# Input x loaded in eight pieces on alternating queues, the first convolution tile converted three strips later, the first norm's sums inside a strip

### What does this kernel compute?

```python
mem_n = rmsnorm(mem, mem_norm)                       # mem: 256 x 1024
mem_kv = mem_n @ w_mem_kv[i]                         # keys and values of the memory
h = rmsnorm(x, norm_mix[0])                          # x: 512 x 1024
proj = h @ a_w_in[0]
u, b_gate, c_gate, q_mem = jnp.split(proj, [768, 1536, 2304], axis=-1)
v = c_gate * u                                       # short convolution, kernel 3
y_tok = b_gate * (w[0] * shift(v, 2) + w[1] * shift(v, 1) + w[2] * v)
y_mem = mem_attention(q_mem, mk, mv)
x = x + concatenate([y_tok, y_mem]) @ a_w_out[0]
```

### What was edited?

The loads of x: before, four transfers of two tiles each, two on each queue, ScalarE's behind the gains. Now eight of one tile, odd ones on the sync engine's queue and even ones on ScalarE's, with x[0] ahead of the gains. The second half of strip 0's weights is still between the odd pieces on the sync queue, after x[1] and x[3]. Its conversion comes after operand 2 where it came after operand 1, and strip 1's conversion after operand 7 where it came after operand 5. The first convolution tile's y_hi moves from n = 5 to n = 8 on ScalarE, its y_lo from n = 5 to n = 9 on VectorE. The four small matmuls of the first norm's sums move from ahead of strip 3 to behind the fourth k of strip 3.

```diff
-    x_in = [sem(f"x_in{i}") for i in range(4)]
+    x_in = [sem(f"x_in{i}") for i in range(KT)]
...
             sp.dma_start(raw[:, 0, 0:mid], a["w8"][0][:, 0:mid]).then_inc(first_in, 16)
-            for j in (1, 3):
-                sp.dma_start(x[:, 2 * j:2 * j + 2, :], a["xT"][:, 2 * j:2 * j + 2, :]).then_inc(x_in[j], 16)
-                if j == 1:
+            for k in (1, 3, 5, 7):
+                sp.dma_start(x[:, k, :], a["xT"][:, k, :]).then_inc(x_in[k], 16)
+                if k == 3:
                     sp.dma_start(raw[:, 0, mid:KT * P], a["w8"][0][:, mid:KT * P]).then_inc(raw_in[0], 16)
...
+            act.dma_start(x[:, 0, :], a["xT"][:, 0, :]).then_inc(x_in[0], 16)
             act.dma_start(gains[:], a["gains"]).then_inc(gains_in, 16)
-            for j in (0, 2):
-                act.dma_start(x[:, 2 * j:2 * j + 2, :], a["xT"][:, 2 * j:2 * j + 2, :])\
-                    .then_inc(x_in[j], 16)
+            for k in (2, 4, 6):
+                act.dma_start(x[:, k, :], a["xT"][:, k, :]).then_inc(x_in[k], 16)
...
             for k in range(KT):
-                act.wait_ge(x_in[k // 2], 16)
+                act.wait_ge(x_in[k], 16)
                 operand(k, G_MIX0)
-                if k == 1:
+                if k == 2:
                     act.wait_ge(raw_in[0], 16)
                     act.activation(w_hi[:, 0, mid:KT * P], raw[:, 0, mid:KT * P], ACT.Copy)\
                         .then_inc(w_hi_ready, 1)
-                if k == 5:
-                    split(1, KT * P)
+            split(1, KT * P)
...
-                if kind == "b":
+                if kind == "b" and i:
                     conv_out(i)
+                if n == 8:
+                    conv_out(0)
...
             for k in range(KT):
                 operand(k, G_MIX0, k + 1)
-                if k == 1:
+                if k == 2:
                     dve.wait_ge(w_hi_ready, 1)
...
-                if k == 5:
-                    split(1, KT * P)
+            split(1, KT * P)
+
+            def conv_low(i):
+                dve.wait_ge(yc_hi_ready, i + 1)
+                dve.tensor_tensor(y_lo[:, i, :], y_s[:], y_hi[:, i, :].bitcast(F32), ALU.subtract)\
+                    .then_inc(yc_lo_ready, 1)
...
-                    dve.wait_ge(yc_hi_ready, i + 1)
-                    dve.tensor_tensor(y_lo[:, i, :], y_s[:], y_hi[:, i, :].bitcast(F32), ALU.subtract)\
-                        .then_inc(yc_lo_ready, 1)
+                    if i:
+                        conv_low(i)
...
                 if n == 9:
+                    conv_low(0)
                     dve.wait_ge(rstd_ready, 2)
...
-                if n == 3:
-                    sums(V_MIX0)
...
                     strip(n, a_hi, a_lo, bank_of(n), ready=(a_lo_ready, 0) if n == 0 else None,
-                          aside=(lambda at, n=n: mem_beside(0, n, at)) if n > N_CONV else None)
+                          aside=(lambda at, n=n: mem_beside(0, n, at)) if n > N_CONV
+                          else (lambda at: sums(V_MIX0) if at == 3 else None) if n == 3 else None)
```

### What does the profiler show before the change?

The page is one execution under the profiler, slowest core; times in us unless marked ns, Lnnn a source line. Parts: engine busy times, 40 slices in busy tenths (PEclk is TensorE's granted clock), DMA queues, the critical chain, the costliest instruction groups (busy, mean ns, idle before and its releaser), DMA issues.

```text
span 1670.6 us, 20561 instructions
## 1 busy us (share of the span) xinstructions
PE 1627.7 (97%) x7720; PEld 1297.5 (78%) x7720; DVE 867.3 (52%) x1170; ACT 571.7 (34%) x963; POOL 138.9 (8%) x123
## 2 busy tenths in 40 slices
PE   7999999999999999999999999999999999999997
PEld 5877778888888876677888888887677677778886
DVE  5566654444523456664444443336666656346443
ACT  5333332232222345543322332321345541233322
POOL 3100200000000100030000001123211101000001
PEclk9999999999999999999999999999999999999999
DMA  6322623222333321132232233251111110222331
GB/s 215 127 78 86 145 89 100 93 95 100 111 104 99 101 76 32 40 108 90 97 100 99 89 121 104 86 195 62 64 51 51 51 64 32 82 101 89 101 101 76
DMA packets 44621, 154.88 MB, mean 93 GB/s; under 512 B 5229, under 2 KB 9998, under 8 KB 44046
## 3 DMA queue, kind: packets, MB, share of 16 engines
q1 hardware_dynamic: 40594, 146.92, 26.1%
q10 hardware_dynamic: 3964, 7.11, 1.9%
HBM read 149.55 MB, written 4.45 MB: 92 GB/s over the span
## 4 chain that ended last, share of the span: by engine, by line
PE 56%; DVE 4%; issue 1%; ACT 1%; DVEq 0%; POOL 0%; ACTq 0%; POOLq 0%
PE ps L1743 15%; PE ps L1745 15%; PE ps L1744 15%; PE ps L2096 1%; PE ps L2110 1%; PE ps L2132 1%; PE ps L2156 1%; PE ps L2196 1%; PE ps L2195 1%; PE ps L2197 1%; DVE w_lo L1057 1%; ACT w_hi L683 1%; DVE windows L1435 1%; PE ps L1918 0%; PE ps L2044 0%
## 5 line engine op out<-in xcount | busy, mean ns | idle before, releaser
L1743 PE MATMUL ps<-a_hi,w_hi 128*128 128x512 f32 (+1 forms) x1368 | 545.9, 399 | 15.0 <-DVE a_lo L1062 8.9
L1745 PE MATMUL ps<-a_hi,w_lo 128*128 128x512 f32 (+1 forms) x1368 | 533.9, 390 | 0.0
L1744 PE MATMUL ps<-a_lo,w_hi 128*128 128x512 f32 (+1 forms) x1368 | 533.7, 390 | 0.0
L1057 DVE TENSOR_TENSOR w_lo<-raw,w_hi 128x1024 fp32r<-128x1024 f32 (+4 forms) x262 | 335.3, 1280 | 285.5 <-ACT w_hi L683 280.2
L683 ACT ACTIVATE w_hi<-raw 128x1024 fp32r<-128x1024 f32 (+4 forms) x262 | 274.6, 1048 | 307.6 <-PE ps L1745 277.3
L1743 PEld LDWEIGHTS ps<-a_hi,w_hi 128*128 128x128 f32 (+1 forms) x1368 | 256.6, 188 | 80.7 <-issue 17.0
L1745 PEld LDWEIGHTS ps<-a_hi,w_lo 128*128 128x128 f32 (+1 forms) x1368 | 256.5, 187 | 55.6
L1744 PEld LDWEIGHTS ps<-a_lo,w_hi 128*128 128x128 f32 (+1 forms) x1368 | 256.8, 188 | 53.0 <-issue 1.9
L1083 DVE TENSOR_TENSOR tmp<-ps,rstd 128x512 f32<-128x512 f32 x121 | 83.4, 691 | 160.2 <-PE ps L1745 150.0
L1743 PE MATMUL ps<-g_hi,w_hi 128*128 128x512 f32 x352 | 136.9, 389 | 0.0
L1744 PE MATMUL ps<-g_lo,w_hi 128*128 128x512 f32 x352 | 136.9, 389 | 0.0
(11 more groups left out here) (271 smaller groups left out, 1738.3 us busy)
## 6 DMA issues: line engine op xcount, KB each, us to landing
raw<-w SPq DMA_DIRECT2D x135, 512.0 KB, 3.4
raw<-w8b SPq DMA_DIRECT2D x70, 512.0 KB, 3.5
raw<-w_down SPq DMA_DIRECT2D x32, 704.0 KB, 4.0
w<-cmp_w SPq DMA_DIRECT2D x2, 2048.0 KB, 10.8
raw<-w_out_first SPq DMA_DIRECT2D x8, 320.0 KB, 2.9
rel_scratch<-table ACTq DMA_DIRECT2D x1, 2298.0 KB
raw<-w_nsa_o SPq DMA_DIRECT2D x8, 256.0 KB, 2.5
out<-o_t SPq DMA_DIRECT2D x4, 512.0 KB, 2.7
```

The costliest lines, as they stand in the source:

```text
L1057: dve.tensor_tensor(w_lo[:, slot, 0:w], raw[:, raw_slot, 0:w], w_hi[:, slot, 0:w].bitcast(F32), ALU.subtract).then_inc(w_lo_ready, 1)
L1743: pe.matmul(o, wh, a_h, start=start and at == 0, stop=False)
L1744: pe.matmul(o, wh, a_l, start=False, stop=False)
L1745: ins = pe.matmul(o, wl, a_h, start=False, stop=stop and at == kt - 1)
```

### What were the times without the change?

| what | us |
|---|---|
| median of 3 executions | 1674.92 (1672.32 to 1675.72) |
| the profiled execution, its own time | 1672.52 |
| its span in the trace | 1670.6 |
| TensorE matmuls busy | 1627.7 (97%) |
| VectorE busy | 867.3 (52%) |
| ScalarE busy | 571.7 (34%) |
| GpSimd busy | 138.9 (8%) |

### What was expected?

TensorE, busy 97% of the span, was taken as the bound, with gains only in its idle stretches near the start. Terms: -0.6 + 0.5 - 2.1 - 0.7 = -2.9 us, so 1672.0 us, range 1669.3 to 1674.6.

### What happened to the run time?

Run time stayed within half a per cent, down by 0.18%.

The changed kernel takes 1671.59 us, the median of 14 executions (1670.32 to 1674.17), the kernel before 1675.07 (1672.32 to 1677.35, 14 executions). The ratio is 0.9982, 95% interval 0.9975 to 0.9990, which is 3.0 us less (1.7 to 4.2). The profiled execution took 1671.56 us, its span is 1669.5 us.

A forecast was written before the change was run, and what follows sets the result against it.

The forecast's parts named there:

- the conversion of the first convolution tile: Convolution tile's conversion, ahead of strip 7's weight conversion on ScalarE: moving it removes TensorE's 2.07 us wait, -2.1 us.
- what is won early reaches the end: Whole kernel: every later wait hangs on strips being done, so time won in TensorE's early idle stretches should reach the end.
- The start: Loads of x and first squares: squares start 0.6 us earlier than 14.03, so strip 3 gains 0.6 us, not 2.
- Its mechanism: ScalarE waits for strip 0's second weight half, landing as before, one operand (0.66 us) further on; the squares' chain sets strip 3.
- The first matmul: TensorE's first matmul, at the start: moves from 8.86 to about 6.8 as x[0] alone lands earlier; that lead doesn't last.
- The sums: First norm's small matmuls, moved inside strip 3: they cost their own time there, +0.5 us.
- The memory norm's wait: TensorE's 0.92 us wait at 54.65: the memory's squares come earlier, so 0.7 us of it goes.

### Why was the prediction right in its sum, with three terms off?

The main cause of the outcome is the conversion of the first convolution tile. Before, ScalarE stood 2.62 us for y_s with the weight conversion of strip 7 behind it, and TensorE stood 2.07 us ahead of that strip. With the conversion moved alone, that wait is gone and the kernel took 1672.37 us where the kernel before took 1675.28, and 2.04 us less among executions with the same mean granted clock. The prediction had 2.1 us for it. That was right, and so was the claim that what is won early reaches the end.

The start was mis-sized: the prediction gave it 0.6 us, and the loads in eight pieces alone brought 1.27 at equal mean clock. Its mechanism held, that ScalarE waits for the second half of strip 0's weights and the chain of squares behind it sets strip 3. But that half landed earlier too: ScalarE took it up at 8.24 instead of 8.87 (8.07 to 8.60 in the four profiles with the new loads, 8.52 to 9.10 in the four with the old). Why it landed earlier no run shows. These 0.6 us and the 0.6 us of one operand more done by then make the squares' move from 14.03 to 12.80, and strip 3 moved with them, from 29.75 to 28.41.

The first matmul was foreseen at 6.8 and came at 7.51. For 6.8 the first operand would have had to start at about 5.15, as 1.65 us lie between the two in both kernels. But ScalarE issues its share of the loads itself, now five transfers where it issued three, and its first instruction behind them started at 3.38 instead of 2.15 (timeline of the kernel before):

```profile
2.15 1.28 ACT L742 ACT_TABLE_LOAD   x1 [2.15 <-issue]
```

So the conversion of strip 0's first half ended only at 5.40, and the gains, now issued behind x[0], held the first operand until 5.86. The later first matmul cost nothing, as what is behind hung on the squares.

The sums were mis-sized: +0.5 was predicted, taken from the busy time of four rows of the memory norm. But this norm has 512 tokens where the memory's has 256, and the trace has eight rows for its sums. They take 0.95 us, the strip's next matmul comes 0.81 us late, and at equal mean clock the sums cost 0.66 us when they alone are moved, 0.96 us by comparison of the changed kernel with one whose sums are back ahead of the strip. With them put back the kernel took 1670.88 us, the changed kernel 1671.59: this part of the change is a loss.

The memory norm's wait was the step that failed: the prediction had 0.7 of its 0.92 us go, with the memory's squares coming earlier, and the wait is 1.09 (1.10 with the conversion moved alone). The last squares stand behind the weight conversion of strip 8 on ScalarE, and that is released by a strip of TensorE (timeline of the kernel after, ScalarE, then GpSimd's additions):

```profile
49.81 1.06 ACT L683 ACTIVATE w_hi<-raw 128x1024 fp32r<-128x1024 f32 x1 [1.06 <-PE ps L1750]
50.77 0.71 ACT L692 ACTIVATE sq<-memx 128x256 f32<-128x256 f32 x2
```
```profile
51.25 2.34 POOL L590 TENSOR_TENSOR acc<-acc,sq 128x256 f32<-128x256 f32 x2 [0.39 <-ACT sq L692]
```

So the sums at 53.73 move with the strips and their wait stays. Before, GpSimd's own pace over six additions (6.90 us from 47.60) was the limit; taking it away brought the order of ScalarE's work forward as the next one.

The terms as measured (conversion -2.04, loads -1.27, sums +0.66 to +0.96) give -2.35 to -2.65; a fit over 125 executions with one price for each fall of TensorE's granted clock has -2.30 (plus or minus 0.23) for the whole change. The prediction's -2.9 is near that because its errors cancelled in part: the start 0.7 too small a gain, the sums 0.2 to 0.5 too small a cost, the memory norm's 0.7 not there at all. The rest of the measured 3.0 (by medians 3.5) agrees with TensorE's clock, which falls to half for over 3 us after some of its waits, in some executions: 0.86 falls an execution instead of 1.68, at 1.60 us each, is 1.3 us. The prediction did not think of it, so that its number came as close as it did is in part luck. Why the falls are fewer is open. Over all kernels with the convolution's conversion moved there are 35 falls in 41 executions, over those without it 144 in 84; yet filling strip 7's wait with dummy matmuls in the kernel before left them at 1.67, plus or minus 0.6 (and the time at a ratio of 0.9996), so that wait alone doesn't explain them. Whether it comes from where later waits fall in time was not tried.

### What carries over to other kernels?

A conversion whose result is wanted much later, standing in a fixed program order ahead of one that TensorE waits for next, costs its whole wait; move it behind, and look what stands next in that chain. Small matmuls in a stretch where TensorE is idle anyway cost nothing here, and inside a strip they cost their own time. When a gain is of the size of one fall of the clock (1.60 us here), compare executions with the same mean granted clock, or one profile of each will mislead: here the two traces differ by 1.1 us and the medians by 3.5.

### What did the runs show of the hardware?

In these kernels TensorE's granted clock fell to half behind waits of 1.1 to 2.1 us, in part of the executions and at different places. At strip 3 it fell after 1.94 us of wait, and in two other profiles after 0.95 us of small matmuls and 1.11 or 1.15 us of wait; at strip 7 after 2.07 us; at 1424 to 1428 us after transposes and 1.4 us of wait; and once behind 1.90 us of wait that ended at 194.50. Waits of about the same length in the same places passed without a fall in other profiled executions. At strip 3 the fall came in all three profiles where it starts at 28.23 to 28.41, and in none of the five where it starts later (28.76 to 29.98); whether the time of the start is the reason was not tried. A fall lasted over 3 us and cost 1.60 us. The kernel's executions lie in steps of that size: before, 1672.8, 1674.4, 1675.7 and 1677.6 us on average at mean clocks of 0.998, 0.997, 0.996 and 0.995.

A subtraction on VectorE of 128 x 1024 took 2.31 us while GpSimd was adding squares of 128 x 512 (from 13.55 to 26.15), where it took 1.21 to 1.23 us with GpSimd not adding (timeline of the kernel after):

```profile
12.93 1.23 DVE L1058 TENSOR_TENSOR w_lo<-raw,w_hi 128x1024 fp32r<-128x1024 f32 x1
18.38 2.31 DVE L1058 TENSOR_TENSOR w_lo<-raw,w_hi 128x1024 fp32r<-128x1024 f32 x1 [4.23 <-ACT w_hi L683]
50.90 1.23 DVE L1058 TENSOR_TENSOR w_lo<-raw,w_hi 128x1024 fp32r<-128x1024 f32 x1 [1.52 <-ACT w_hi L683]
```

The Trainium skill, "GPSIMD Engine Reference", Key points, has the two engines share their paths to on-chip memory, with contention for VectorE instructions that read two inputs there; this one reads two. The trace agrees in part. The one at 12.93 overlapped the start of the additions at 13.55 and kept its 1.23 us, and so did the one at 50.90, under additions of 128 x 256 from 51.25 on; under such additions others took up to 1.67 us (at 48.81 in the kernel before).
